# Broadcasts by matmul instead of transpose, rotary heads stored in six pieces, and S5 tables one step earlier, in a two-layer hybrid trunk

### What is the reference?

```python
for l in range(DEPTH):                      # DEPTH = 2, SEQ = 256, D_MODEL = 4096
    h = rms_norm(x, norm_g[l])
    z = h @ w_in[l]                         # (256, 4096) @ (4096, IN_COLS)
    ...                                     # split_cols(z)
    y_s5 = rms_norm(s5_mixer(s5_u, ...), s5_out_g[l]) * silu(s5_gate)
    y_mla = rms_norm(mla_mixer(mla_cq, mla_ckv, mla_kr, positions, ...), mla_out_g[l]) * silu(mla_gate)
    y_gla = gla_mixer(gla_q, gla_k, gla_v, gla_glr, ...) * silu(gla_gate)
    y_lru = rms_norm(rglru_mixer(lru_u, ...), lru_out_g[l]) * silu(lru_gate)
    x = x + concatenate([y_s5, y_mla, y_gla, y_lru]) @ w_out[l]
return rms_norm(x, final_g)

def rope(x, positions):                     # on 64 of each head's 192 query and key columns
    x1, x2 = x[..., :32], x[..., 32:]
    return concatenate([x1 * cos - x2 * sin, x2 * cos + x1 * sin])
```

### Which lines change?

Five things change. "spread" broadcasts by float32 matmuls against the identity instead of transposes. The k permutation reads 64 rows instead of 128. The order of the rotary quadrants differs: the constants of the two permutations, the signs of the sines and the partitions to which the rotary query heads are stored. Those stores go out as six per part (one of 64 partitions and two of 32, for each of two heads), all in one step, where before four stores of 64 partitions went out in one step each. And ScalarE makes the S5 tables at steps 31 (of the pair before), 7, 15 and 23 instead of 0, 8, 16 and 24, with the input of the next group at 25 instead of 26.

```diff
--- before.py
+++ after.py
@@ -61,7 +61,7 @@


 PARTS, PADS = _head_parts()
-R_STORES = 4
+R_STORES = 6
 PART_STORES = tuple(R_STORES if kind == "r" else 1 for kind, _, _, _ in PARTS)


@@ -385,8 +385,8 @@
                 pe.wait_ge(rcol_ready, count)
                 for i, d in enumerate(dsts):
                     for b in range(2):
-                        last = nc.tensor.transpose(d[:, P * b:P * b + P], rcol[:, 2 * i + b:2 * i + b + 1].to_broadcast([P, P]),
-                                                   kc[:, K_ID:K_ID + P])
+                        last = mm(d[:, P * b:P * b + P], rcol[:, 2 * i + b:2 * i + b + 1].to_broadcast([P, P]),
+                                  kc[:, K_ID:K_ID + P], start=True, stop=True)
                 last.then_inc(rstd_ready, 1)

             def s5_in(it):
@@ -502,7 +502,7 @@
                 def k_turn():
                     pe.wait_ge(scaled, l * 13 + 3)
                     pe.wait_ge(bu_read, (l * G8 + 7) * 4 + 4)
-                    mm(ps[:, B_A, 0:T], kc[:, K_PERM1:K_PERM1 + P], kg[:, :], start=True,
+                    mm(ps[:, B_A, 0:T], kc[0:ROPE, K_PERM1:K_PERM1 + P], kg[0:ROPE, :], start=True,
                        stop=True).then_inc(kperm_ready, 1)

                 def k_sum():
@@ -784,8 +784,8 @@
                 A(gb[0:64, :], ga[0:64, :], ACT.Abs).then_inc(act_prep, 1)
                 act.wait_ge(act_prep, 1)
                 A(rope[0:64, :], gb[0:64, :], ACT.Sin, bias=HALF_PI[0:64], scale=-1.0).then_inc(act_prep, 1)
-                A(rope[64:96, :], ga[64:96, :], ACT.Sin).then_inc(act_prep, 1)
-                A(rope[96:128, :], ga[96:128, :], ACT.Sin, scale=-1.0).then_inc(act_prep, 1)
+                A(rope[64:96, :], ga[64:96, :], ACT.Sin, scale=-1.0).then_inc(act_prep, 1)
+                A(rope[96:128, :], ga[96:128, :], ACT.Sin).then_inc(act_prep, 1)

             def x_hi(p):

@@ -834,10 +834,11 @@

             def s5_steps(it, g, ready=None, more=True):

-                steps = {8 * j: [lambda j=j: s5_tables(it, j)] for j in range(4)}
-                steps[17] = [lambda: s5_next(it)]
+                steps = {7: [lambda: s5_tables(it, 1)], 17: [lambda: s5_next(it)], 15: [lambda: s5_tables(it, 2)],
+                         23: [lambda: s5_tables(it, 3)]}
                 if more:
-                    steps[26] = [lambda: s5_inputs(it + 1, g + 1, ready)]
+                    steps[25] = [lambda: s5_inputs(it + 1, g + 1, ready)]
+                    steps[31] = [lambda: s5_tables(it + 1, 0)]
                 return steps

             for l in range(L):
@@ -887,7 +888,7 @@
                     steps = {0: [lam_exponent], 8: [turn_sines], 12: [rope_sines], 16: [x_root]}
                     for c, i in SQUARES_AT.items():
                         steps[c - CH_PAIR] = steps.get(c - CH_PAIR, []) + [lambda i=i: x_square(i)]
-                steps.update({20: [lambda: s5_inputs(l * G8, 0, l * 13 + 2)]})
+                steps.update({20: [lambda: s5_inputs(l * G8, 0, l * 13 + 2)], 23: [lambda: s5_tables(l * G8, 0)]})
                 pre_pair(1, steps, one=True)
                 own.restart()
                 pre_pair(2, s5_steps(l * G8, 0, l * 13 + 3))
@@ -938,15 +939,16 @@
                     z0, dst = LATENTS[n]
                     A(dst[:, :, 0, :], zb[:, z0:z0 + 2, :], ACT.Copy).then_inc(lat_hi_made, 1)

-                def store_part(p, n=0):
+                def store_part(p):
                     kind, i, _, _ = PARTS[p]
                     act.wait_ge(acc_read, h_l + (H_MID + 8 + p + 3))
                     stored = part_stored[p % 3]
                     if kind == "r":
-                        e, half = n // 2, n % 2
-                        g = l * G8 + 4 * i + e
-                        dst = heads[g:g + 3:2, 64 * half:64 * half + 64, 1, :].rearrange("g p t -> p g t")
-                        act.dma_start(dst, hf[p % 3][64 * e:64 * e + 64, :, :]).then_inc(stored, 16)
+                        for e in range(2):
+                            g = l * G8 + 4 * i + e
+                            for to, at, n in ((0, 0, 64), (64, 32, 32), (96, 0, 32)):
+                                dst = heads[g:g + 3:2, to:to + n, 1, :].rearrange("g p t -> p g t")
+                                act.dma_start(dst, hf[p % 3][64 * e + at:64 * e + at + n, :, :]).then_inc(stored, 16)
                     else:
                         dst = heads[bass.ds(l * G8 + 2 * i, 2), :, "q_kv".index(kind), :]
                         act.dma_start(dst.rearrange("g p t -> p g t"), hf[p % 3][:, :, :]).then_inc(stored, 16)
@@ -962,8 +964,8 @@
                     steps[at] = steps.get(at, []) + [lambda n=n: lat_hi(n)]
                 for p, (kind, i, c, chunks) in enumerate(PARTS):
                     steps[c + chunks - 1] = steps.get(c + chunks - 1, []) + [lambda p=p: part_evac(p)]
-                    for n in range(PART_STORES[p]):
-                        steps[c + chunks + n] = steps.get(c + chunks + n, []) + [lambda p=p, n=n: store_part(p, n)]
+                    if c + chunks < MID_END:
+                        steps[c + chunks] = steps.get(c + chunks, []) + [lambda p=p: store_part(p)]
                 for c in range(MID_END):
                     if c + LOOK in PADS:
                         act.wait_ge(raw_loaded[(c + LOOK) % RAW],
@@ -2161,10 +2163,10 @@

     c = np.zeros((P, NK), np.float32)
     r = np.arange(32)
-    for a, b in ((0, 0), (1, 1), (2, 0), (3, 1)):
+    for a, b in ((0, 0), (1, 1), (2, 1), (3, 0)):
         c[32 * b + r, K_PERM1 + 32 * a + r] = 1
     for a in range(4):
-        for b in ((0, 3), (1, 2), (1, 2), (0, 3))[a]:
+        for b in ((0, 2), (1, 3))[a % 2]:
             c[32 * b + r, K_PERM2 + 32 * a + r] = 1
     c[:, K_ID:K_ID + P] = np.eye(P)
     i = np.arange(P)
```

### What does the profiler show before the change?

The page is one execution under the profiler, slowest core; times in us unless marked ns, Lnnn a source line. Parts: engine busy times, 40 slices in busy tenths (PEclk is TensorE's granted clock), DMA queues, the critical chain, the costliest instruction groups (busy, mean ns, idle before and its releaser), DMA issues.

```text
span 2727.5 us, 53306 instructions
## 1 busy us (share of the span) xinstructions
PE 2695.0 (99%) x15762; PEld 2330.4 (85%) x15762; DVE 2062.3 (76%) x3304; ACT 1590.0 (58%) x2860; POOL 765.9 (28%) x795
## 2 busy tenths in 40 slices
PE   8999999999999999999999999999999999999997
PEld 7888888888888888888888888888888888888886
DVE  7899999766667685555779999997766666855555
ACT  6655555766566575555655555566656656655553
POOL 0455555401101041111405555552010111411111
PEclk9999999999999999999999999999999999999998
DMA  8656666685656557777666655656765665666665
GB/s 300 210 173 191 181 184 183 178 269 175 186 176 184 179 168 217 211 211 212 200 189 180 185 182 177 190 176 196 250 192 168 183 188 163 190 201 200 200 199 180
DMA packets 291477, 530.36 MB, mean 194 GB/s; under 512 B 32144, under 2 KB 43168, under 8 KB 290976
## 3 DMA queue, kind: packets, MB, share of 16 engines
q1 hardware_dynamic: 268448, 493.13, 60.1%
q10 hardware_dynamic: 22912, 35.73, 3.9%
HBM read 511.95 MB, written 16.78 MB: 194 GB/s over the span
## 4 chain that ended last, share of the span: by engine, by line
PE 92%; DVE 5%; ACT 1%; issue 1%; DMA 1%; ACTq 0%; DVEq 0%; SPq 0%
PE ps L360 57%; PE ps L364 28%; DVE w L1255 2%; ACT w L742 1%; PE ps L400 1%; PE ps L411 1%; PE ps L701 1%; PE ps L476 1%; DMA hd<-heads 0%; PE ps L579 0%; PE ps L580 0%; PE ps L629 0%; DVE zb L1937 0%; PE ps L625 0%; PE ps L475 0%
## 5 line engine op out<-in xcount | busy, mean ns | idle before, releaser
L360 PE MATMUL ps<-hb,w 128*128 128x512 f32 x5712 | 1817.0, 399 | 12.2 <-DVE w L1421 6.8
L1255 DVE TENSOR_TENSOR w<-raw,w 128x512 fp32r<-128x512 f32 x1812 | 1350.9, 756 | 594.4 <-ACT w L742 581.3
L742 ACT ACTIVATE w<-raw 128x512 fp32r<-128x512 f32 x1812 | 1127.2, 629 | 898.2 <-PE ps L364 854.6
L364 PEld LDWEIGHTS ps<-hb,w 128*128 128x128 f32 x5712 | 1074.0, 188 | 254.2
L364 PE MATMUL ps<-hb,w 128*128 128x256 f32 x5712 | 1124.7, 278 | 0.0
L360 PEld LDWEIGHTS ps<-hb,w 128*128 128x128 f32 x5712 | 873.7, 189 | 34.3 <-issue 24.1
L360 PE MATMUL ps<-gl,w 128*128 128x512 f32 x784 | 247.0, 396 | 0.1
L364 PEld LDWEIGHTS ps<-gl,w 128*128 128x128 f32 x784 | 147.3, 188 | 34.8
L2134 POOL TENSOR_TENSOR nf<-zb 128x256 f32 (+1 forms) x30 | 26.7, 889 | 514.7 <-DVE zb L1883 514.7
L360 PE MATMUL ps<-w,hb 128*128 128x512 f32 x512 | 163.5, 401 | 1.6 <-DVE w L1255 1.2
L1979 POOL TENSOR_SCALAR sx<-kc,pgp 128x256 f32<-128x256 f32 x64 | 99.9, 1562 | 216.1 <-POOLq L267 128.1
(11 more groups left out here) (341 smaller groups left out, 2238.1 us busy)
## 6 DMA issues: line engine op xcount, KB each, us to landing
raw<-in_w SPq DMA_DIRECT2D x1827, 256.0 KB, 2.8
hd<-heads ACTq DMA_DIRECT2D x16, 512.0 KB, 4.1
zb<-in_x SPq DMA_DIRECT2D x16, 256.0 KB, 6.1
vb<-in_xt SPq DMA_DIRECT2D x8, 512.0 KB, 3.9
s5w<-in_s5w ACTq DMA_DIRECT2D x16, 256.0 KB, 3.2
gate<-in_x ACTq DMA_DIRECT2D x16, 256.0 KB, 4.4
xres<-zb ACTq DMA_DIRECT2D x16, 256.0 KB, 3.8
gate<-xres ACTq DMA_DIRECT2D x16, 256.0 KB, 3.7
```

The lines of the kernel that those rows point to most:

```text
L360: mm(ps[:, 2 * half + j, :], a_hi, m_both, start=(kcs + kk == 0), stop=False, skip_group_check=True)
L364: return mm(ps[:, 2 * half + j, T:], a_lo, m_hi, start=False, stop=(kcs + kk == nk - 1), skip_group_check=True)
L742: A(w2[:, d, :, 0, :], raw[:, s, :, :], ACT.Copy).then_inc(hi_ready, count)
L1255: V.tensor_tensor(w2[:, d, :, 1, :], raw[:, s, :, :], w2[:, d, :, 0, :].bitcast(F), ALU.subtract).then_inc(w2_ready, count)
```

### What were the times without the change?

| | before |
|---|---|
| median of 3 runs | 2729.33 us (2726.81 to 2729.45) |
| profiled execution, own time | 2729.33 us |
| its span in the profile | 2727.5 us |
| TensorE busy | 2695.0 us (99%) |
| VectorE busy | 2062.3 us (76%) |
| ScalarE busy | 1590.0 us (58%) |
| GpSimd busy | 765.9 us (28%) |
| chain that ended last | TensorE 92%, VectorE 5%, ScalarE 1% |
| granted TensorE clock, mean | 0.997 |

### Faster or slower?

Run time went up by 0.61%.

| | before | after |
|---|---|---|
| median of 6 runs each | 2729.15 us (2726.81 to 2731.67) | 2745.47 us (2744.15 to 2747.48) |
| span of the profiled execution | 2727.5 us | 2745.9 us |
| TensorE busy | 2695.0 us | 2702.3 us |
| TensorE instructions | 15762 | 15804 |
| TensorE waits for split weights (VectorE, lines 1255 and 1257) | 5.6 us, 13 times | 17.2 us, 25 times |

The ratio is 1.0061, with a 95% interval of 1.0051 to 1.0073: 16.3 us slower.

What follows compares the result with a forecast made beforehand. The prediction took TensorE to bound the kernel and summed 4.6 us for broadcasts, 4.5 for rotary stores and 1 for S5 tables to 10 us, giving 2739 us, range 2731 to 2751.

Steps and rivals of the forecast that it cites:

- TensorE is the bound, so its added instructions are paid in full: Broadcasts of "spread" on TensorE, busy 99% of the span: 42 rewritten instructions at 0.11 us each add about 4.6 us.
- Six store issues in a row outlast the lead of the weight copies: Rotary stores on ScalarE's queue: six hold it 3.6 to 4.4 us, about 1.1 us stall at four parts, 4.5 us.
- The tables one step earlier cost about 1 us net: S5 tables on ScalarE: at step 15 the eviction comes about 2 us later, the lead covers nearly all; 1 us net.
- three-chunk lead: Split-weight copies run three chunks, 4.2 us, ahead of TensorE; copy and subtraction need 1.4 us of it.
- The gain on the other side: Stores hidden, matmuls at half cost, tables removing 2 to 3 us of S5 waits: 2728 us; 0.22 for within 0.2%.
- No saving from the k permutation with 64 rows: The k permutation reading 64 rows was forecast to save nothing visible.

### Why was the prediction right in direction and range, and short in two terms?

The change made the kernel 16.3 us slower (2729.15 to 2745.47 us; ratio 1.0061, interval 1.0051 to 1.0073). The forecast was 10 us slower, with a range of 2731 to 2751 us. The main cause is the burst of rotary stores: put alone into the kernel before, six stores per part in one step made it 10.5 us slower (2739.56 against 2729.03 us). The matmul broadcasts alone cost 4.9 us and the early tables alone 4.0. These add to 19.4 us where 16.3 were measured together; the intervals are 2.5 to 3.3 us to each side, so the sum and the whole agree as well as they can be told. Part of the difference shows in the profiles: the stages with the bursts gained 9.2 us in the changed kernel and 10.5 with the stores alone.

1. **TensorE is the bound, so its added instructions are paid in full.** Right. The step said that 42 transposes become 84 instructions and add 4.6 us, from instructions of 0.27 us that start 0.11 to 0.12 us apart. The matmul broadcasts alone cost 4.9 us (ratio interval 1.0010 to 1.0028). At one broadcast in the trace four more instructions took 0.50 us more, 0.125 each, which gives 42 x 0.125 = 5.3 us. The terms of the page "TensorE: Matmul & The Clock Gate" in the Trainium skill call the transpose mode four times faster for float32; here a transpose is one instruction where a 128x128 float32 matmul is two of the same spacing, so a factor of two, and the measurement decides.

2. **Six store issues in a row outlast the lead of the weight copies.** The mechanism was right and its size was off: 4.5 us forecast, 10.5 measured with the stores alone. The length of the burst was forecast well (3.6 to 4.4 us against 3.66 and 4.24 in the first layer's two parts, 3.60 and 3.54 in the second's). What was wrong was the stall behind it, taken as 1.1 us for every part.

   In the changed kernel the stalls were 1.01 and 2.45 us in the first layer and 0.96 and 1.77 in the second, 6.2 in all (7.4 with the stores alone). A layer's second burst comes three chunks after the first, and the copies had not yet won back their lead: TensorE ran on for 4.2 us from the start of each first burst, but only for 3.3 from the start of each second one. In the first layer the second burst was also 0.6 us longer than the first, because one of its six issues took 1.31 us.

   And where TensorE had stood for 2.45 us, its granted clock was then 0.55 and 0.60 in the two stretches of 2 us after it, which is the 1.2 GHz level for most of them, against 1.00 before and after; a pair of wide matmuls took 1.22 us in place of 0.73. In the changed kernel the two head stages of the two layers gained 5.6 and 3.6 us, of which 3.5 and 3.0 were waits for weights. The lower clock took about 1.5 us of the rest in the first layer: three pairs of wide and narrow matmuls took 3.66 us from start to start behind the wait of 2.45 us, and 2.21 behind that of 1.01. That is an estimate from these rows, and some 0.6 us in each layer stay without a cause.

   That it is the burst, and neither the number nor the size of the stores, was shown by issuing the same six stores one per step: 2729.28 against 2729.03 us, no difference. Fewer stores in a burst were not run.

3. **The tables one step earlier cost about 1 us net.** The size was off and the place was wrong. The tables alone cost 4.0 us (2733.00 against 2729.03). The forecast looked at the table at step 15 and reasoned that it waits for VectorE's product and pushes the eviction back. It does: it waited 1.01 us and the eviction came behind it. But the three-chunk lead covered that. So it is luck that this term had the right sign.

   With the tables at 31, 7 and 15 early, and the fourth and the next group's input left at their steps 24 and 26, the kernel took 2727.66 against 2729.03 us, no slower than before, though the tables still waited 35.7 us for VectorE.

   The cost came at step 23, where the table waits for a second reader of the old one, GpSimd's product. That product took 1.6 to 1.7 us in every pair before, and about 3.46 us in 10 of the 16 pairs of the changed kernel, and a table that came a step earlier met its end with a wait of up to 2.8 us. In these ten pairs, and in none of the other six, the copy and subtraction directly behind it then reached TensorE 0.3 to 0.8 us late, 6.5 us in all; the next group's input runs only behind these copies. The long product alone did not cost: it came in six pairs of the run with the fourth table at step 24, where the table waited at most 1.4 us.

   How often it comes differs between the profiled executions: 10 pairs in the changed kernel, whose S5 stages gained 6.6 us, and three with the tables alone, in an execution 0.8 us above the median before. This fits the spread of that run, 2729.80 to 2735.51 us. In the trace before, that product ended 0.6 us before the table at step 24 started, which the forecast did not price. GpSimd's third product before, and after (ns least, median, most):

```profile
L1990 POOL TENSOR_TENSOR lg<-g,tab x16: 1592/1657/1667, 127.7 to 1807.5; 128x512 f32<-128x512 f32 x16
```

```profile
L1992 POOL TENSOR_TENSOR lg<-g,tab x16: 1594/3458/3472, 125.3 to 1820.5; 128x512 f32<-128x512 f32 x16
```

   The page "GPSIMD Engine Reference" of the Trainium skill, in its specifications, says that GpSimd's interfaces to SBUF are shared with VectorE and contended by instructions with two SBUF inputs. The trace agrees that the two slow each other: beside the 3.46 us product VectorE's own product took 0.68 us, and beside one of 1.66 us it took 1.78. Either one gives way or the other: in the long case VectorE ran its product and two subtractions, 1.9 us, before GpSimd's was over 1.2 us later, and in the short case VectorE's product ended 0.55 us behind GpSimd's. What decides which is left open: GpSimd's starts 0.4 us ahead in both cases, and the longer GpSimd product was seen only in kernels with early tables.

4. **The gain on the other side.** The forecast gave the tables a chance to remove the 2 to 3 us of weight waits of the S5 stages. With the first three tables early and the fourth in its place these waits did fall in layer 0 (from 2.4 to 1.4 us), but the time did not move beyond its interval (0.9986 to 1.0005).

5. **No saving from the k permutation with 64 rows.** Right, and the new row order, on which the forecast put nothing, cost nothing that shows either: the changed kernel with its stores spaced and its fourth table and input back at steps 24 and 26, all else as changed, was 5.2 us slower than before, where the matmul broadcasts alone cost 4.9. An effect under some 2.5 us could hide in the noise.

### What carries over to other kernels?

Work that is fed by an in-order engine a few chunks ahead tolerates a stall up to that lead, and then needs several chunks to win it back, so price a second stall that comes within that time by what is left of the lead and not like the first. DMA issues on such an engine belong one per step between the feeding copies; the same 24 stores cost 10.5 us in four bursts and nothing when spaced. Before work is moved earlier, look up every reader that the moved work waits for, on each engine, and take the longest time that this reader can have beside its neighbours, not the one of a quiet stretch.

### What did the runs show of the hardware?

- TensorE's granted clock fell from 1.00 to 0.55 and 0.60 (stretches of 2 us) after it had stood idle for 2.45 us, and not after waits of 1.01 and 1.77 us. It was back at 1.00 about 4 us later. With the bursts alone, behind a wait of 2.71 us, it was 0.86 and then 0.50.
- A burst of issues gained nothing from smaller pieces: the same bytes split in six took 3.54 to 4.50 us in a row, 0.59 to 0.75 for each, where the four issues of 64 partitions before took 0.60 to 0.73 each, 2.4 to 2.6 us in sum. Spaced one per step, the medians of the six were 0.48 to 0.51. Single issues took 1.31, 1.56 and 2.11 us, which nothing here explains.
- The same GpSimd product on 128x512 float32 took 1.66 or 3.46 us, and the VectorE product beside it 1.78 or 0.68.
